# All expert weight tiles loaded in two halves of 1 MB

## The chip, the cores and the metric

The program runs on one core of one Trainium2 chip. The metric is the device time of one execution in microseconds (us). The kernel before takes 1499.81 us, the median of three runs (1498.01 to 1502.18). TensorE multiplies, VectorE, ScalarE and GpSimd work beside it, and SyncE does nothing here but wait and issue DMAs, which 16 DMA engines carry out.

## The reference, cut to what matters

One decoder block over 1024 tokens of width 1024, in float32: adaLN, gated linear attention and differential attention, their merge, and then a mixture of experts. Each token goes to 2 of 32 experts, and the tokens are sorted by expert into blocks of 128 rows:

```python
def expert_block(args):
    xi, e = args
    return (jax.nn.silu(xi @ w1[e]) * (xi @ w3[e])) @ w2[e]
yb = lax.map(expert_block, (xb, block_e)).reshape(P, D)
out = jnp.zeros((T + 1, D), h.dtype).at[slot_tok].add(yb)[:T]
```

w1 and w3 are 1024x512, w2 is 512x1024, so each expert has three weight tiles of 2 MB, and the stage reads 96 of them (192 MB in all).

## The kernel before, in words

Everything up to the merged residual is done by about 950 us; the last third of the time is the expert stage, and the change is in it alone.

**Blocks and passes.** There are 22 blocks of 128 rows, in the order `TURN`. A block is four groups of 32 rows, and each group belongs to one expert (`QUADS`), so a block needs the tiles of one expert or of two. A block has three passes on TensorE, w = 0 (w1), 1 (w3) and 2 (w2): `up(n)` (line 1395 on) does the first two, and `down(n)` the third. In a pass the weights are the moving operand, 128x512 at a time. An up pass goes through its tile in eight steps k of 512 columns, a down pass in four steps of 1024; each goes from the first half of the tile to the second. From block 3 on the order is: transpose the hidden rows of block n-1, `up(n)`, transpose the rows of block n+1, `down(n-1)`. `PASSES` (line 53) is this order.

**Buffers.** A tile fills one of ten buffers of 16 KB in each partition (`ew`, line 328: parts of HT, R1, R3, R4, which the profile names R, and WK). `BUF` says which buffer a tile (w, r) goes to, and `FREED_BY` which pass has to be done with the buffer first. Ten tiles are loaded ahead; `LATE` lists the other 86 in the order in which they are loaded.

**Loads.** SyncE goes through that list in one loop (lines 574 to 580) and issues each load when the pass named by `FREED_BY` has freed the buffer. All go to one DMA queue. A tile in `HALVED` (line 73) is loaded by two DMAs of 1 MB, the lower half of each partition's row by `load_lo` (line 513) and the upper by `load_hi` (line 518): the lower one waits only until the old tile's first half has been used, and each half counts on a semaphore of its own (`ew_ld`, `in_ld`). Any other tile is loaded by `load_ew` (line 511) as one DMA of 2 MB, once all of the old tile has been used. The two tiles of the last pass (lines 583 to 594) are loaded as halves, the upper half in two quarters.

**Waits on TensorE.** At step k = 0 a pass waits for `ew_ld` of each tile that it uses, and, for a tile in `HALVED`, in the middle of the pass (k = 4 in an up pass, k = 2 in a down pass) for `in_ld` (lines 1410 to 1412 and 1455 to 1457):

```python
if k == 0:
    e.wait_ge(ew_ld[BUF[w, r]], 16 * LOAD_NO[w, r])
if k == 4 and (w, r) in HALVED:
    e.wait_ge(in_ld[BUF[w, r]], HI_BASE[BUF[w, r]] + 16 * HI_NO[w, r])
```

GpSimd meanwhile gathers the rows of coming blocks from HBM and adds finished rows to the output by indirect DMAs; they go to a queue of their own (q0) on the same 16 DMA engines, the loads to q1.

Of the kernel before, what the change touches and what calls it, by code (L numbers as in the profile page):

```python
# [54 lines left out]
BUF = {(0, 1): 0, (1, 1): 1, (0, 2): 2, (1, 2): 3, (2, 1): 4, (2, 2): 5, (0, 0): 6, (1, 0): 7, (2, 0): 8,  # L55
       (0, 3): 9}
# [13 lines left out]
LOADS = _n  # L70
assert len(set(QUADS[NB - 1])) == 2 and NB % 2 == 0 and TURN[NB - 1] >= NFB
LATE = list(FREED_BY)
HALVED = set(BUF) - set(LATE[12:-14])
HI_NO = {x: sum(BUF[y] == BUF[x] and y in HALVED for y in list(BUF)[:i + 1]) for i, x in enumerate(BUF)}
LAST = sorted(set(QUADS[NB - 1]))
assert [x for x in BUF][-2:] == [(2, r) for r in LAST] and set((2, r) for r in LAST) <= HALVED
HI_BASE = [160, 160, 160, 160, 32, 32, 256, 256, 80, 48]
# [44 lines left out]
def build(nc, io, out):  # L122

    with ExitStack() as ctx:
# [240 lines left out]
        def _(sp_):  # L365
# [139 lines left out]
            def load_ew(w, r, ex):  # L505
                if (w, r) in HALVED:
                    load_lo(w, r, ex)
                    load_hi(w, r, ex)
                else:
                    j = BUF[w, r]  # L510
                    e.dma_start((ew_down if w == 2 else ew_up)[j], (w1_v, w3_v, w2_v)[w][ex]).then_inc(ew_ld[j], 16)

            def load_lo(w, r, ex):
                j, n = BUF[w, r], 2 if w == 2 else 4
                e.dma_start((ew_down if w == 2 else ew_up)[j][:, 0:n, :],
                            (w1_v, w3_v, w2_v)[w][ex][:, 0:n, :]).then_inc(ew_ld[j], 16)
# [57 lines left out]
            for w, r in list(BUF)[NPRE:-2]:  # L574
                ex = expert_of(r)
                used, b = FREED_BY[w, r]
                for half, load in ((0, load_lo), (1, load_hi)) if (w, r) in HALVED else ((1, load_ew),):
                    if used == 2:
# [198 lines left out]
        def _(e):  # L777
# [620 lines left out]
            def up(n, u):  # L1398
# [5 lines left out]
                for w in range(2):  # L1404
                    for k in range(KT):
                        if n <= 1 and w == 0:
                            e.wait_ge(s["m_eva" if k >= 4 else "m_evd"], 4 * n + 2 + k % 4)
                        for r in sorted(set(q)):
# [4 lines that stand above are left out]
# [21 lines left out]
            def down(n):  # L1434
# [17 lines left out]
                for k in range(4) if n < NB - 1 else []:  # L1452
                    for r in sorted(set(q)):
                        if k == 0:
                            e.wait_ge(ew_ld[BUF[2, r]], 16 * LOAD_NO[2, r])
                        if k == 2 and (2, r) in HALVED:
                            e.wait_ge(in_ld[BUF[2, r]], HI_BASE[BUF[2, r]] + 16 * HI_NO[2, r])
# [1294 lines left out]
```

## Time and profile before

| what | value |
|---|---|
| median of three runs | 1499.81 us |
| the profiled execution's own time | 1502.34 us |
| its span, first to last instruction | 1500.6 us |
| TensorE busy | 1451.3 us, 97% |
| mean granted TensorE clock | 0.993 of full |
| loads of 2048 KB by line 511 | 60, issued from 1048.8 to 1382.2 us |
| bytes read from HBM | 277.47 MB |

The profile's rows name an engine, a line of the kernel, the operation and what it writes and reads, with counts and times. Line 779 is the helper through which nearly all matmuls go. A DMA share of 1.00 means that all 16 DMA engines are busy; values a little above come from packets that overlap. The landing of a DMA is the last of the 16 engines' increments of its semaphore.

### The profile page before, as it was taken

What the parts mean: (1) busy time and instruction counts of PE and PEld (TensorE: products, weight loads), DVE (VectorE), ACT (ScalarE), POOL (GpSimd) and SP (SyncE); (2) the same over time, 40 slices, a digit from 0 to 9 for tenths busy, and PEclk for the clock granted to TensorE, in tenths of its full rate; (3) what the DMA queues carried; (4) which work ended last, traced back from release to release, by engine and by line L of the source; (5) the groups of instructions that cost most, each with busy time, mean ns of one, the idle gap of its engine ahead of it and who ended that gap; (6) DMA issues with size and microseconds to landing.
All of it is one profiled execution on the core that took longest, in us unless ns stands there. A gap on an engine that the chain in (4) does not pass through costs nothing. (4 is left out here: it accounts for less than half of the span.)

```text
span 1500.6 us, 20824 instructions
## 1 busy us (share of the span) xinstructions
PE 1451.3 (97%) x8338; PEld 706.0 (47%) x8338; DVE 580.6 (39%) x1186; ACT 339.9 (23%) x674; POOL 109.4 (7%) x142
## 2 busy tenths in 40 slices
PE   7999999999999999999999999999998899999996
PEld 3444456887876555444444444543332233333332
DVE  4497444646474237322222455661111011111111
ACT  3513332333236333111111122311110011111110
POOL 2000000000000000000000001001111111111111
PEclk9999999999999999999999999999999999999999
DMA  9790100000012110211121842599999999999994
GB/s 355 256 354 1 64 1 1 29 29 29 29 57 57 29 28 1 56 42 42 42 98 49 327 155 111 210 349 403 417 406 418 401 366 378 405 416 405 405 413 163
DMA packets 80280, 292.48 MB, mean 195 GB/s; under 512 B 13408, under 2 KB 42302, under 8 KB 61505
## 3 DMA queue, kind: packets, MB, share of 16 engines
q1 hardware_dynamic: 73634, 274.51, 46.6%
q0 software_dynamic: 6560, 16.77, 4.4%
q8 instruction: 61, 1.00, 0.3%
q14 instruction: 25, 0.20, 0.0%
HBM read 277.47 MB, written 20.09 MB: 198 GB/s over the span
## 5 line engine op out<-in xcount | busy, mean ns | idle before, releaser
L779 PE MATMUL PS<-R 128*32 128x512 f32 (+6 forms) x3965 | 785.1, 566 | 22.7 <-DMA R<-in_ada_w 9.4
L779 PEld LDWEIGHTS PS<-R 128*32 128x32 f32 (+3 forms) x3965 | 291.4, 132 | 400.2 <-issue 372.2
L779 PE MATMUL PS<-HT,R 128*32 128x512 f32 (+2 forms) x1424 | 340.3, 599 | 3.8 <-DMA HT<-in_expert_w 2.2
L1903 DVE TENSOR_TENSOR R<-R,PS 128x512 f32<-128x512 f32 x131 | 95.6, 746 | 472.8 <-PE PS L779 472.8
L779 PE MATMUL PS<-R,HT 128*128 128x512 f32 (+1 forms) x672 | 235.4, 506 | 3.1 <-ACT R L1526 1.5
L779 PEld LDWEIGHTS PS<-HT,R 128*32 128x32 f32 (+1 forms) x1424 | 113.4, 128 | 149.0 <-issue 148.1
L779 PEld LDWEIGHTS PS<-R,HT 128*128 128x128 f32 x672 | 125.7, 191 | 94.2 <-issue 81.4
L1526 ACT ACTIVATE R<-PS 128x512 f32<-128x512 f32 (+4 forms) x119 | 71.3, 610 | 430.8 <-PE PS L779 295.6
L779 PE MATMUL PS<-WK,R 128*32 128x512 f32 (+1 forms) x464 | 107.9, 601 | 0.0
L1911 DVE SCALAR_TENSOR_TENSOR R<-PS,R,gate 128x1024 f32<-128x1024 f32 (+1 forms) x23 | 28.5, 1238 | 129.8 <-PE PS L779 123.3
L737 POOL DMA_INDIRECT out_rows<-R x36 | 52.3, 1453 | 303.0 <-DVE R L1911 160.6
L1526 ACT ACTIVATE R<-PS,att_nm 128x128 f32<-128x128 f32 (+7 forms) x64 | 46.8, 736 | 108.8 <-DVE att_nm L1907 108.8
L1526 ACT ACTIVATE R<-PS,S,A 128x128 f32<-128x128 f32 x92 | 34.4, 456 | 159.0 <-PE PS L1348 159.0
L1903 DVE TENSOR_TENSOR R<-R 128x512 f32<-128x512 f32 (+13 forms) x95 | 59.2, 638 | 19.1 <-PE PS L779 16.3
L1526 ACT ACT_TABLE_LOAD x30 | 38.5, 1283 | 96.1 <-PE PS L779 93.6
L1526 ACT ACTIVATE R<-R 128x512 f32<-128x512 f32 (+7 forms) x49 | 31.8, 655 | 104.3 <-DVE R L1903 100.3
L1526 ACT ACTIVATE WK<-R 128x128 f32<-128x128 f32 (+2 forms) x56 | 34.2, 611 | 80.5 <-DVE R L1903 77.4
L2122 DVE TENSOR_REDUCE att_mx<-PS 128x2 f32<-128x256 f32 (+7 forms) x32 | 43.3, 1354 | 20.6 <-PE PS L779 20.4
L1526 ACT ACTIVATE WK<-PS 128x512 f32<-128x512 f32 (+9 forms) x50 | 30.6, 611 | 87.3 <-PE PS L935 48.7
L1911 DVE SCALAR_TENSOR_TENSOR R<-R,cact 128x2048 f32<-128x2048 f32 (+1 forms) x23 | 46.6, 2026 | 3.0 <-DMA R<-in_ada_w 0.6
L779 PE MATMUL PS<-R,gate 128*128 128x256 f32 (+1 forms) x224 | 47.1, 366 | 0.0
L779 PE MATMUL PS<-R,WK 128*128 128x128 f32 (+1 forms) x352 | 44.6, 279 | 2.1 <-DVE R L1907 1.6
(263 smaller groups left out, 851.8 us busy)
## 6 DMA issues: line engine op xcount, KB each, us to landing
R<-in_expert_w SPq DMA_DIRECT2D x36, 2048.0 KB
R<-in_expert_w SPq DMA_DIRECT2D x46, 1024.0 KB, 15.6
HT<-in_expert_w SPq DMA_DIRECT2D x17, 2048.0 KB, 21.8
HT<-in_expert_w SPq DMA_DIRECT2D x18, 1024.0 KB, 12.5
R<-in_ada_w SPq DMA_DIRECT2D x16, 1024.0 KB, 7.0
WK<-in_expert_w SPq DMA_DIRECT2D x7, 2048.0 KB
R<-in_w_in SPq DMA_DIRECT2D x24, 512.0 KB, 3.9
R<-in_ada_w SPq DMA_DIRECT2D x16, 512.0 KB, 10.7
```

Source lines behind the costliest of these rows:

```text
L737: e.indirect_dma_start(out, bass.IndirectOffsetOnAxis(idx, 0), rows_out, None, compute_op=ALU.add, bounds_check=T - 1, oob_is_err=False).t ...
L779: return nc.tensor.matmul(o, l, r, start=a, stop=z)
L1526: return nc.scalar.activation(o, i, f, **kw)
L1903: return v.tensor_tensor(o, a, b, op)
L1911: return v.scalar_tensor_tensor(out=o, in0=a, scalar=c, in1=b, op0=op0, op1=op1)
L2122: att(v.tensor_reduce(att_mx[:, i % 2, :], score_v[:, :, 0:(i + 1) * P], AX.X, ALU.max))
```

## The change

`HALVED` leaves out `LATE[12:-14]`, 60 tiles, in the kernel before. Now it is all tiles:

```diff
 LATE = list(FREED_BY)
-HALVED = set(BUF) - set(LATE[12:-14])
+HALVED = set(BUF)
 HI_NO = {x: sum(BUF[y] == BUF[x] and y in HALVED for y in list(BUF)[:i + 1]) for i, x in enumerate(BUF)}
```

Each of the 60 tiles is then loaded by the loop through `load_lo` and `load_hi` instead of `load_ew`:

```python
for half, load in ((0, load_lo), (1, load_hi)) if (w, r) in HALVED else ((1, load_ew),):
    if used == 2:
        e.wait_ge(s["m2_mm"], 2 * b + half + 2)
    else:
        e.wait_ge(s["m1_mm"], 4 * b + 2 * used + half + 1)
    load(w, r, ex)
```

and `up` and `down` wait for the two halves of these tiles separately.

## Rows read from the trace of the kernel before

**Rows 1.** The page: busy tenths of the DMA engines in 40 slices.

```profile
DMA  9790100000012110211121842599999999999994
```

**Rows 2.** Waits of TensorE for expert tiles: total us, times, longest.

```profile
PE PS L779 <- DMA R<-in_expert_w: 7.5, 4, 4.5
PE PS L779 <- DMA WK<-in_expert_w: 4.0, 1, 4.0
PE PS L779 <- DMA HT<-in_expert_w: 2.2, 1, 2.2
```

**Rows 3.** Windows: length, busy time by engine, granted clock, DMA share, GB/s.

```profile
1000.00:1061.00 61.00, 59.36 (x539) 21.59 (x540) 15.21 (x37) 7.50 (x17) 8.85 (x7) 1.00 1.02 413
1061.00:1200.00 139.00, 126.11 (x1100) 42.12 (x1096) 17.63 (x30) 14.08 (x31) 18.22 (x14) 0.96 1.01 409
1200.00:1250.00 50.00, 50.00 (x456) 16.62 (x452) 9.30 (x17) 6.89 (x16) 7.52 (x6) 1.00 0.96 358
1250.00:1395.00 145.00, 145.00 (x1320) 47.05 (x1316) 22.48 (x37) 16.77 (x37) 23.50 (x18) 1.00 1.01 408
1395.00:1465.00 70.00, 70.00 (x638) 22.46 (x628) 10.79 (x19) 8.09 (x18) 9.42 (x7) 1.00 1.02 406
1465.00:1490.00 25.00, 23.26 (x205) 8.04 (x202) 4.93 (x9) 1.19 (x2) 2.98 (x2) 1.00 0.59 205
```

**Rows 4.** Timeline of TensorE at its three long waits: start, length, work.

```profile
1130.92 0.62 PE L779 MATMUL PS<-R 128*32 128x512 f32 x2 [3.98 <-DMA WK<-in_expert_w]
1141.90 8.34 PE L779 MATMUL PS<-HT,R 128*32 128x512 f32 x60 [2.21 <-DMA HT<-in_expert_w]
1193.30 8.77 PE L779 MATMUL PS<-R 128*32 128x512 f32 x64 [4.53 <-DMA R<-in_expert_w]
```

**Rows 5.** Windows right behind the first long wait and a short one.

```profile
1131.00:1136.00 5.00, 5.00 (x32) 1.63 (x35) 0.00 (x0) 0.00 (x0) 0.00 (x0) 0.66 1.03 395
1465.00:1470.00 5.00, 4.21 (x44) 1.60 (x44) 0.00 (x0) 0.60 (x1) 1.42 (x1) 1.00 0.94 369
```

**Rows 6.** Line 511, the whole loads, with issue to landing.

```profile
L511 SPq DMA_DIRECT2D R<-in_expert_w x36: 332/333/342, 1048.8 to 1376.4; - x36
DMA to landing us min/median/max: 15.5/21.8/31.5
```

**Rows 7.** HT tiles, loads issued 1095 to 1115 us.

```profile
L511 SPq DMA_DIRECT2D HT<-in_expert_w x2: 332/332/333, 1102.7 to 1110.3; - x2
DMA to landing us min/median/max: 31.5/31.5/31.5
```

**Rows 8.** Queue of the loads, 1061 to 1200 us, whole loads: packets, MB, share.

```profile
q1 hardware_dynamic: 3583, 52.12, 88.2%
```

**Rows 9.** Queue of the loads, 1250 to 1395 us, whole loads: packets, MB, share.

```profile
q1 hardware_dynamic: 3708, 53.98, 87.7%
```

**Rows 10.** Queue of the loads, 1415 to 1460 us, halves: packets, MB, share.

```profile
q1 hardware_dynamic: 2428, 17.69, 93.9%
```

**Rows 11.** Queue of the loads, 1430 to 1450 us, halves: packets, MB, share.

```profile
q1 hardware_dynamic: 1126, 8.18, 97.5%
```

**Rows 12.** Timeline of TensorE in the last passes.

```profile
1465.83 0.62 PE L779 MATMUL PS<-HT,R 128*32 128x512 f32 x2 [0.79 <-DMA R<-in_expert_w]
1473.25 7.07 PE L779 MATMUL PS<-R 128*32 128x512 f32 x64
1481.78 9.14 PE L779 MATMUL PS<-R 128*32 128x512 f32 x68 [0.87 <-ACT R L1526]
```

**Rows 13.** Line 592, the last two quarter loads.

```profile
L592 SPq DMA_DIRECT2D R<-in_expert_w x2: 1967/2578/3189, 1459.2 to 1461.4; - x2
DMA to landing us min/median/max: 23.5/24.0/24.4
```

**Rows 14.** Line 520, an upper half with an almost empty queue.

```profile
DMA to landing us min/median/max: 7.9/7.9/7.9
```

**Rows 15.** Timeline of SyncE: issues of the last loads.

```profile
1452.46 12.08 SPq L592 DMA_DIRECT2D R<-in_expert_w  x4
```


## The prediction

> **What bounds the kernel now.** I read the page first, then the windows of the expert stage, then the waits and the timeline of TensorE at the places that the windows pointed to, and last the load queue's share. The page says that TensorE is busy nearly all the time, which looks as if loads could not matter. The slices of the DMA engines say otherwise: from about 1000 us on they read 9 to the end [rows 1]. The windows put both beside each other [rows 3]. From 1000 to 1465 us the DMA share is 1.01 or 1.02, but for 1200 to 1250 with 0.96. TensorE is full from 1200 to 1465, and loses 12.9 us (139.00 - 126.11) between 1061 and 1200. So two resources are full at once, and in each stretch one has to ask which of them is late for the other.
>
> Between 1061 and 1200 it is the loads. TensorE's waits for expert tiles are 13.7 us in all (7.5 + 4.0 + 2.2) [rows 2], and three of them, 3.98, 2.21 and 4.53 us, make 10.7 of it [rows 4]. One can be followed: an HT tile issued at 1110.3 us lands 31.5 us later, at 1141.8, and the pass that waited starts at 1141.9 [rows 4, 7]. Its buffer had been free for 31 us; the tile stood in the queue. A whole load takes about 5 us of the 16 engines (below), and even the least delay from issue to landing is 15.5 us [rows 6]. The waits therefore end when the queue gets to the tile, not when a buffer comes free. Behind the first long wait the granted clock is 0.66 over 5 us: about 3.4 us at 1.2 GHz instead of 2.4 (0.34 x 5 x 2), which costs 1.7 us. Behind the 0.79 us wait at 1465 it stays at 1.00 [rows 5].
>
> At the end it is the loads again. The second-last up pass starts at 1465.83 after 0.79 us of waiting for a tile, and from there on TensorE runs through its last passes with only a fixed wait of 0.87 us for ScalarE [rows 12]. The last quarter load is issued at 1461.4 and lands 23.5 us later, at 1484.9 [rows 13]. The pass that began at 1481.78 needs it for its last quarter, at about 1481.8 + 3/4 x 6.9 = 1486.9: 2.0 us to spare. So the wait at 1465 is the tight one, and whatever makes the queue later there moves the end by as much.
>
> **The change part by part.**
>
> *Issues.* 60 DMAs of 2 MB [36 of them in rows 6] become 120 of 1 MB. SyncE spends 0.33 us on an issue [rows 6], so 20 us more, spread over 330 us in which it does nothing else: cost nothing while the queue is 15 us or more deep. The last four issues took 12 us together [rows 15]: in the stretch of halves SyncE is held up at issue. The queue then has work, so I cost that at nothing too; were that cover gone, an issue 2 us late would be 2 us at the end.
>
> *The lower half goes out earlier*, by the 3.4 us of half a pass (7.07 us for 64 instructions in rows 12, halved). In a queue at least 15 us deep this moves no landing: nothing. It counts only where engines are idle: 0.04 x 50 = 2.0 us between 1200 and 1250 [rows 3]. Ends: 0 and -2.0 - 3.4 = -5.4 us at the tail. I take 0, since the engines that I see idle need not be the late one of the 16.
>
> *A pass may start on its lower half.* That is what shortens waits. The upper half takes half a load, 2.5 us, and is needed 3.4 us after the start, so it is there in time. At each long wait TensorE could start 2.5 us sooner than now. These are not added up: each wait ends at a landing time of a full queue, so being early at one only makes the next longer. What is left behind the wait at 1193 is 2.5 us less the queue's own lateness there.
>
> *The price of two for one.* From 1061 to 1200 the queue moved 52.12 MB in 0.882 x 139 us, 2.352 us per MB, or 4.93 us for a tile of 2.097 MB [rows 8]; from 1250 to 1395 it comes to 4.94 [rows 9]. The same for halves, 1415 to 1460: 0.939 x 45 / 17.69 = 2.389 us per MB, 5.01 us a tile [rows 10]; 1430 to 1450: 5.00 [rows 11]. So a tile in halves takes 0.07 us longer (0.06 to 0.08). Over 60 tiles 4.2 us (3.6 to 4.8). By 1200 some 25 tiles have gone through (52.12 / 2.097), 1.7 us, so the gain at 1193 shrinks to 0.8 us.
>
> *The tail.* The tile that the pass at 1465.83 waits for lands 4.2 us later, and the pass starts at 1470.0. TensorE gets there within a microsecond or so of its old time, so it waits up to 5 us (0.8 + 4.2) there or in a pass or two before. Waits of 2.2 to 4.5 us had the half clock behind them, one of 0.8 did not [rows 4, 5]. Ends for this: 0 and two dips, 3.4 us; I take one, 1.7 us, as the wait is nearest to those of rows 4. All later passes follow back to back, and the last quarter moves with the rest.
>
> *TensorE's added waits*, one or two in the middle of a pass. Passes on halved tiles, at the tail, take 7.07 us for 64 instructions [rows 12], and the stretch from 1395 on has no idle time at all [rows 3]: nothing.
>
> Sum: 4.2 + 1.7 = 5.9 us. Against the profiled execution's own 1502.34 us that is 1508.2. This execution was 2.5 us above the median of 1499.81, so I put the change on the median: 1505.7 us.
>
> *A rule that speaks louder against the change.* An upper half that met an almost empty queue landed 7.9 us after issue [rows 14], while halves in the full queue need only 2.5 us of it each. The Trainium skill, page "DMA: Bandwidth & Descriptors", has each DMA cost about 2.0 us fixed plus its bytes, and 1 MB reach 78% of the peak where 16 MB reach 97% (section "Bandwidth"). Were that fixed part paid one after the other, 60 more DMAs would be an estimated 120 us by that page. By that rule the trace does not agree: the halves' queue moves 8.18 MB in 20 us, so the fixed part is latency beside other transfers.
>
> **The rivals.**
>
> *The lateness is taken up on the way.* Between 1200 and 1250 the engines have 2.0 us to spare, so what the queue lost before that is made good and only the tiles loaded after 1250 count: 53.98 / 2.097 = 26 tiles [rows 9] at 0.07, 1.8 us, with no further dip, as the wait at the tail stays near 2.5 us or is split: 1501.6 us. For it: the 0.96. Against it: a pass waits for the last of 16 engines, and 15.5 us of least delay says that this one was never empty.
>
> *Faster: the lower halves' lead reaches the tail.* In the same place, 1200 to 1250, the idle 2.0 us are filled and the queue is fed 3.4 us earlier, so that it ends 5.4 us earlier, less 1.8 us for the 26 tiles behind it: -3.6 us, and with the wait of 0.8 us at 1465 gone too, -4.4: 1495.4 us. It decides from the point where the tile of the pass at 1465.83 lands before 1465. For it: TensorE loses 12.9 us before 1200, so there is something to win. Against it: the depth of the queue.
>
> *Each DMA pays its fixed part in series.* 7.9 - 2.5 = 5.4 us by 60 would be 324 us, 1824 us. The cadence of the halves excludes it.
>
> *Nothing moves*: the price is an artefact of four windows; 1500 us.
>
> **How the numbers follow.** No change is anything within 0.3%, 4.5 us, which a measurement of this kernel can hardly tell. Forecast 48%: with one dip 5.3 to 6.5 us, slower, and without it 3.6 to 4.8, about on the line; I give it 0.37 slower, 0.11 same. Taken up on the way 24%, same. The lead reaches the tail 18%: 0.10 faster, 0.08 same. Series 1%, slower. Nothing moves 9%: 0.07 same, 0.02 slower (more dips or held-up issues). Sums: faster 0.10, same 0.50, slower 0.40. The forecast's own range, with 3.6 us and no dip up to 4.8 us and two dips, is 1503.4 to 1508.0. To hold 8 in 10 it is widened to the lead's case below and a little above two dips: 1496 to 1509.
>
> **What would show it.** The price: the queue's share per MB from 1061 to 1395 at 2.38 or 2.39 us instead of 2.35. The shorter waits: the long wait near 1193 ends within 1 to 2 us before its old time, with TensorE's loss between 1061 and 1200 still above 10 us. The tail: a wait of 3 to 5 us for a tile in the passes between 1413 and 1470, half clock behind it, and the last quarter landing near 1489. I am wrong if that quarter lands at 1485 or before, if the price per MB is that of whole loads, or if waits for tiles appear between 1200 and 1395.

## The result, and the profile after

The changed kernel takes 1504.36 us, the median of 15 runs (1502.24 to 1508.06), against 1500.51 (1498.01 to 1504.12) for the kernel before in the same series. The ratio is 1.0028, 95% interval 1.0021 to 1.0035: 4.2 us slower, 3.2 to 5.3 (the two medians differ by 3.9). The profiled execution took 1503.82 us, with a span of 1502.1.

The windows of the expert stage, as in [rows 3]: length, busy time of TensorE, of its weight loads, of VectorE, ScalarE and GpSimd, granted clock, DMA share, GB/s.

```profile
1000.00:1061.00 61.00, 59.57 (x540) 21.60 (x544) 14.52 (x35) 6.91 (x16) 8.86 (x7) 1.00 1.02 412
1061.00:1200.00 139.00, 125.77 (x1124) 42.04 (x1120) 19.12 (x33) 14.57 (x33) 18.23 (x14) 0.99 1.02 405
1200.00:1250.00 50.00, 50.00 (x460) 16.07 (x454) 7.85 (x15) 6.45 (x15) 7.52 (x6) 1.00 1.01 389
1250.00:1395.00 145.00, 145.00 (x1320) 47.05 (x1316) 22.48 (x37) 17.41 (x38) 23.53 (x18) 1.00 1.02 405
1395.00:1465.00 70.00, 66.65 (x604) 21.50 (x596) 10.77 (x19) 8.11 (x18) 9.75 (x8) 1.00 1.01 402
1465.00:1490.00 25.00, 23.61 (x198) 7.92 (x198) 3.90 (x8) 0.60 (x1) 2.67 (x2) 0.93 0.52 180
```

Three things are to be seen. TensorE still loses 13.2 us between 1061 and 1200. The DMA share between 1200 and 1250 has gone from 0.96 to 1.01: the engines are no longer short of work there (two more profiles of before, below, have 0.99 and 0.98). And TensorE, which was full from 1395 to 1465, now loses 3.35 us there.

TensorE's waits for expert tiles, as in [rows 2]: total us, times, longest.

```profile
PE PS L779 <- DMA R<-in_expert_w: 7.6, 2, 4.0
PE PS L779 <- DMA HT<-in_expert_w: 6.6, 3, 4.0
PE PS L779 <- DMA WK<-in_expert_w: 2.8, 1, 2.8
```

They were 13.7 us and are 17.0; two more profiles of before have 13.1 and 11.6 us, and a second one of the changed kernel 15.6. The timeline of TensorE shows where, as in [rows 4, 12]: start, length, work, and in brackets the idle time before it.

```profile
1126.72 0.62 PE L779 MATMUL PS<-R 128*32 128x512 f32 x2 [2.77 <-DMA WK<-in_expert_w]
1137.78 7.36 PE L779 MATMUL PS<-HT,R 128*32 128x512 f32 x64 [3.98 <-DMA HT<-in_expert_w]
1178.66 7.07 PE L779 MATMUL PS<-HT,R 128*32 128x512 f32 x64 [2.44 <-DMA HT<-in_expert_w]
1189.70 8.77 PE L779 MATMUL PS<-R 128*32 128x512 f32 x64 [3.96 <-DMA R<-in_expert_w]
...
1465.52 0.62 PE L779 MATMUL PS<-HT,R 128*32 128x512 f32 x2 [3.68 <-DMA R<-in_expert_w]
...
1483.17 9.14 PE L779 MATMUL PS<-R 128*32 128x512 f32 x68 [0.87 <-ACT R L1526]
```

The waits before 1200 end 3.6 to 4.2 us earlier than before (1193.30 to 1189.70, 1130.92 to 1126.72), but most of that is not the change's: 0.8 us is the stage's own earlier start in this execution, and more is the lateness of this one profile of before. Measured from the end of the stage's first half pass, the wait near 1190 ends at 222.0 and 221.3 us in two profiles of the changed kernel, and at 224.8, 222.5 and 223.0 in three of before: 1.8 us earlier by the means, 1.1 without the first profile.

The pass at 1465 is the last up pass (w3 of the last block): its end is the last increment that up passes give, and two down passes follow it. The prediction and the expectations call it the second-last up pass. Its wait ends at almost the same time (1465.83 to 1465.52), but is 3.68 us long instead of 0.79. Behind it the clock fell, which it had not in [rows 5]; the window right behind it:

```profile
1465.00:1470.00 5.00, 4.48 (x28) 1.54 (x32) 0.00 (x0) 0.00 (x0) 1.10 (x1) 0.68 0.85 320
```

And so the pass that began at 1481.78 begins at 1483.17: from the start of the last up pass to the start of the last pass it is 17.65 us, and was 15.95. The queue of the loads, as in [rows 8, 9], from 1061 to 1200 and from 1250 to 1395 us: packets, MB, share of the 16 engines' time.

```profile
q1 hardware_dynamic: 7078, 51.54, 88.6%
...
q1 hardware_dynamic: 7366, 53.64, 88.4%
```

0.886 x 139 / 51.54 is 2.39 us per MB, in the second window the same: 5.01 us for a tile where whole loads took 4.93 and 4.94.

### The profile page after: what moved, and what is told of

The parts are those of the page before. It is cut to its first block and busy times, and to the rows that moved or that the text cites. A ratio compares the mean times of both kernels' runs of the same rounds, so it can differ in the third digit from the quotient of the medians.

```text
span 1502.1 us, 21039 instructions
## 1 busy us (share of the span) xinstructions
PE 1449.8 (97%) x8338; PEld 706.2 (47%) x8338; DVE 580.7 (39%) x1186; ACT 340.4 (23%) x674; POOL 109.5 (7%) x142
## 5 line engine op out<-in xcount | busy, mean ns | idle before, releaser
L779 PE MATMUL PS<-HT,R 128*32 128x512 f32 (+2 forms) x1424 | 340.7, 596 | 10.2 <-DMA HT<-in_expert_w 6.4
```

The costliest lines, as they stand in the source:

```text
L779: return nc.tensor.matmul(o, l, r, start=a, stop=z)
```

## The experiments

One measure runs through them: the semaphore records of the trace give the end of the stage's first half pass (968.49 us in the first profile of before) and the landing of the last quarter load. Their distance says how late the queue is at the end, free of what comes ahead of the stage. From there to the end of the last matmul pass it took 4.0 us in the first profile of before. The sum of the two is the length of the stage: 520.4, 519.6 and 517.6 us in before, 522.6 and 522.4 in the changed kernel. Each of these numbers is from one execution. All ratios are to the kernel before, run beside each.

| kernel | ratio, 95% interval | us over before | first half pass to last landing | last landing to last pass |
|---|---|---|---|---|
| before, three profiles | | | 516.4, 513.5, 513.8 | 4.0, 6.1, 3.8 |
| changed, two profiles | 1.0028, 1.0021 to 1.0035 | 4.2 | 516.3, 516.1 | 6.3, 6.3 |
| halves in front only | 1.0017, 1.0007 to 1.0027 | 2.6 | 514.7 | 4.7 |
| halves behind only | 1.0014, 1.0005 to 1.0024 | 2.1 | 515.0 | 3.8 |
| two DMAs only | 1.0033, 1.0021 to 1.0045 | 5.0 | 517.2 | 4.6 |
| changed, wait filled | 1.0021, 1.0012 to 1.0030 | 3.2 | 517.3 | 4.6 |
| by partitions, 0 to 63 and 64 to 127 | one run 1675.80 us, five 1748 to 1756 | 176, and 248 to 256 | 764.0 | 6.5 |
| by even and odd partitions | 1.0008, 0.9996 to 1.0019 | 1.2 | 514.4 | 4.0 |
| quarters | 1.0068, 1.0050 to 1.0085 | 10.2 | 524.2 | 4.3 |
| whole from the start | 1.0003, 0.9993 to 1.0014 | 0.5 | 515.5 | 4.0 |
| before, wait filled | 1.0008, 0.9997 to 1.0019 | 1.2 | 514.0 | 6.2 |

**The changed kernel once more.** No edit.

> The changed kernel as it is, for a second profile. Theory A (the queue: halves cost 0.07 us a tile on the late one of the 16 engines, which counts from where the queue last ran low, about 1240 us, so 29 tiles and some 2 us at the last passes) and theory B (the clock: TensorE waits less before 1200 us, comes earlier to the last passes, waits longer there and then runs at half clock for 3.4 us, 1.7 us of cost) together give 3.7 us over before. Both expect here 1504 us, a wait of 3 to 5 us for a tile between 1413 and 1470 us and a dip of the clock behind it. If the dip is missing in this profile and the time is the same, B falls.

Ratio 1.0028 (1.0018 to 1.0038). The dip is there again, at 1466.7 us by the clock records, and the distance from landing to last pass is 6.3 us again.

**Front and back.** `HALVED` with the 31 tiles in front, or with the 29 behind.

```diff
-HALVED = set(BUF)
+HALVED = set(BUF) - set(LATE[43:-14])    # front halves
+HALVED = set(BUF) - set(LATE[12:43])     # back halves
```

> Halves for the 31 tiles LATE[12:43], loaded up to about 1240 us, whole loads for the 29 behind them. Theory A: nothing of the price is left at the end, within 0.5 us of before. Theory B: TensorE still comes earlier to the last passes and waits longer there, so the dip is there: 1.7 us slower than before. A third way, that the earlier start on lower halves is kept: 2 us faster than before.

> Halves for the 29 tiles LATE[43:-14] only. Theory A: the last loads land 2 us later, so 2.0 us slower than before, and 3.7 with a dip if the wait of 0.8 us grows beyond 2. Theory B alone: TensorE comes to the last passes as in the kernel before, so no dip and no change.

Front 2.6 us slower (1.1 to 4.1), back 2.1 (0.8 to 3.6). The back's time is as theory A had it, but its one profile is of an execution 2.5 us below its median and does not show the late end: the last quarter lands at 515.0, 0.4 later than the mean of before, and TensorE does not wait at the last up pass. The front is not within 0.5 us of before, and its interval takes in the 1.7 of theory B; its profile has the longer wait but not the half clock behind it:

```profile
1465.02 0.62 PE L779 MATMUL PS<-HT,R 128*32 128x512 f32 x2 [3.20 <-DMA R<-in_expert_w]
```

The landing there is 514.7, among those of before, so in this execution the front's cost is not that the queue is late at the end. Whether it is the dip, in other executions than the profiled one, is not shown. A gain of 2 us is excluded.

**Two DMAs, and nothing gained by them.** In the loop both halves wait for the whole buffer, and a pass waits for both at k = 0:

```diff
+MID = set(LATE[12:-14])
+                    last_half = 1 if (w, r) in MID else half
-                        e.wait_ge(s["m2_mm"], 2 * b + half + 2)
+                        e.wait_ge(s["m2_mm"], 2 * b + last_half + 2)
...
+                            if k == 0 and (w, r) in MID:
+                                e.wait_ge(in_ld[BUF[w, r]], HI_BASE[BUF[w, r]] + 16 * HI_NO[w, r])
```

> The 60 tiles go in two DMAs of 1 MB, but both wait until the whole buffer is free and a pass waits for both before it starts: the price of two DMAs without either gain. Theory A: the queue is as late as in the changed kernel, 2 us at the end, and the long waits before 1200 us are those of before plus up to 2 us: 2 to 3 us slower than before. Theory B: TensorE gains nothing before 1200 us, so there is no longer wait at the end and no dip: same as before. If it is 4 us slower, the whole price of the change is the number of DMAs.

5.0 us slower (3.2 to 6.8). The last quarter lands at 517.2. So the price is there without the gains. The gains of the change, the earlier start of loads and passes, would be worth 0.8 us by the difference, but the two intervals overlap. Its profile has no dip behind a wait of 2.47 us at the last up pass.

**The wait filled.** Matmuls of no use ahead of the last up pass, in the changed kernel 12 and in the kernel before 6:

```diff
+                    if n == NB - 1 and w == 1:
+                        keep_warm(12)
```

> The changed kernel with 12 small matmuls of no use (identity by identity, into the bank that the next pass overwrites) ahead of the second-last up pass, where TensorE otherwise waits 3.7 us for a tile. They take about as long as the wait. Theory B (the clock): no half clock behind it, so 1.7 us faster than the changed kernel, some 2.4 us over before. Theory A alone (the landing of the tile sets the end, and the dip is made good in the wait for ScalarE or GpSimd behind it): no difference from the changed kernel, 4.2 us over before.

3.2 us over before (1.8 to 4.5), 1.0 less than the changed kernel, with intervals that overlap. The timeline of TensorE in it, two rows:

```profile
1460.43 2.94 PE L779 MATMUL PS<-ident 128*128 128x128 f32 x24
1464.43 0.62 PE L779 MATMUL PS<-HT,R 128*32 128x512 f32 x2 [1.05 <-DMA R<-in_expert_w]
```

The clock did not fall there, and from the start of this pass to the start of the last one (1480.38) it took 15.95 us, as in the kernel before, where both profiles of the changed kernel took 17.65: the 1.7 us of the dip. The halves in front and the two DMAs, whose waits of 3.20 and 2.47 us had no dip behind them, took 15.95 as well. The profiles show the step; the times are as it would have them, but do not prove it. The length of a wait did not settle whether a dip followed: of the waits in the changed kernel's first profile the one of 3.98 us had none, and one of 2.21 us in the kernel before had one (1142.2 us by the clock records).

> The kernel before with 6 small matmuls of no use (some 1.5 us) ahead of the second-last up pass. One of the two profiles of before had half clock behind the wait there, one had not. If B holds and the dip comes in about half of the executions, 0.5 to 1 us faster than before; if the matmuls come too late or delay the pass, up to 1 us slower.

1.2 us slower than before (-0.5 to 2.9), so no gain. Its timeline says why:

```profile
1462.86 1.60 PE L779 MATMUL PS<-ident 128*128 128x128 f32 x12
1464.39 0.62 PE L779 MATMUL PS<-HT,R 128*32 128x512 f32 x2
```

No wait was left behind the 1.60 us: in this execution the tile was there when TensorE came, and the filling delayed the pass. In the kernel before, TensorE and the queue reach this place within a microsecond or two of each other.

**More profiles of before.** No edit.

> The kernel before, one more profile: its first one had the load queue 1.8 us later from the first tiles on than all profiles since, measured from the end of the first half pass of the stage. If that was chance, this one has the last quarter landing about 514.6 us behind that point instead of 516.4, and the changed kernel's 516.2 is then 1.6 us late, as theory A has it; if it is again 516.4, the queue of the changed kernel is not late at all.

> A third profile of the kernel before. The last quarter landed 516.4 and 513.5 us behind the first half pass in the two so far, 516.3, 516.1 and 517.3 in the three with all 60 tiles halved. A third value near 514 makes the halves' queue 1 to 2 us late at the end, one near 516.4 leaves it open.

513.5 and 513.8, so the first profile's 516.4 was the odd one. In the third TensorE did not wait at the last up pass at all. The second one shows that the dip is no property of the changed kernel alone; its row at the pass in question, with 1.07 us for what takes 0.62 at full clock (17.45 us from there to the last pass):

```profile
1463.70 1.07 PE L779 MATMUL PS<-HT,R 128*32 128x512 f32 x2 [2.53 <-DMA R<-in_expert_w]
```

**What the price is of: the other cut.** The 60 tiles in two DMAs cut by partitions, with rows of 16 KB, waits as in the run with two DMAs only (shown is the edit of `load_lo`; `load_hi` has `[64:P]`):

```diff
+                if (w, r) in MID:
+                    e.dma_start((ew_down if w == 2 else ew_up)[j][0:64],
+                                (w1_v, w3_v, w2_v)[w][ex][0:64]).then_inc(ew_ld[j], 16)
+                    return
...
```

> As the run with two DMAs only, but the 60 tiles are cut by partitions, 0 to 63 and 64 to 127, so that each row stays 16 KB long: as many DMAs, as many bytes in each, half as many rows in each. If the price of 0.07 us a tile is that of 8 KB rows, the queue moves 2.35 us per MB as with whole loads, and the time is within 1 us of before. If it is the price of a second DMA, the rate is 2.39 and it is 4 to 5 us slower, as with two DMAs by columns.

Neither: of six executions one took 1675.80 us and the others 1748.09 to 1755.57. The profile is of one at 1754.03; what set the one at 1675.80 apart was not followed, but it too is 176 us over before. Its queue from 1061 to 1200 us, and the windows of that stretch:

```profile
q1 hardware_dynamic: 2259, 29.54, 90.7%
...
1061.00:1200.00 139.00, 83.30 (x660) 26.34 (x652) 10.57 (x18) 8.70 (x19) 12.96 (x10) 0.82 1.01 234
```

The engines are as busy as ever, and move 234 GB/s instead of 409; a MB takes 0.907 x 139 / 29.54 = 4.27 us of them instead of 2.35. The same cut into even and odd partitions (`[0:P:2]` and `[1:P:2]` in place of `[0:64]` and `[64:P]`):

> As the run with two DMAs only, the 60 tiles cut by even and odd partitions: rows stay 16 KB, and each DMA covers all of the partitions' range. The cut into 0 to 63 and 64 to 127 halved the queue's rate; if that was because one DMA of it writes to one half of the memory's partitions, this one runs at full rate. Then it tells apart what the halves cost: near before (within 1.5 us) if the price is the 8 KB rows, 4 to 5 us slower if it is a second DMA. If the rate is halved here too, the rows of 16 KB in a 64-row DMA are at fault and nothing is told of the price.

Full rate, and 1.2 us over before (-0.6 to 2.9). Its queue from 1061 to 1200, and for comparison that of the run with two DMAs by columns:

```profile
q1 hardware_dynamic: 3955, 51.83, 87.8%
```

```profile
q1 hardware_dynamic: 7063, 51.43, 88.4%
```

2.355 us per MB against 2.389: the rate of whole loads with two DMAs a tile. The price is in the 8 KB rows, and not in the second DMA. The two kernels issue as many DMAs of the same size at the same places and wait alike, and differ by 3.8 us, with intervals that do not touch (-0.6 to 2.9, 3.2 to 6.8).

**The dose.** Four DMAs of 512 KB with 4 KB rows for each of the 60 tiles, two on each semaphore (shown is `load_lo`; the counts that are waited for grow with them):

```diff
+                if (w, r) in MID:
+                    for c in (slice(0, n // 2), slice(n // 2, n)):
+                        e.dma_start((ew_down if w == 2 else ew_up)[j][:, c, :],
+                                    (w1_v, w3_v, w2_v)[w][ex][:, c, :]).then_inc(ew_ld[j], 16)
+                    return
...
```

> The 60 tiles in four DMAs of 512 KB with 4 KB rows, two quarters per semaphore, otherwise as the changed kernel. In the traces a row of 16 KB takes an engine 615 ns, two of 8 KB 624 and four of 4 KB about 638 (159.5 each), with 9 ns for each DMA's semaphore. A whole tile is then 4.93 us, in halves 5.01, in quarters 5.14: 0.2 us a tile over whole, 12 us over before if the price is paid by every tile (A, as the runs with the front and the back half say), 6 us if only by those behind 1240 us, and 4 us, as the changed kernel, if it is not the queue.

10.2 us slower (7.5 to 12.8). The queue from 1061 to 1200:

```profile
q1 hardware_dynamic: 13731, 50.01, 89.7%
```

0.897 x 139 / 50.01 = 2.493 us per MB, 5.23 a tile, 0.30 over a whole load. Packets overlap more here, though (the DMA share of this window is 1.03, not 1.01), so the busy time overstates the price: by the MB that the queue moved in the 139 us (50.01, and 52.12, 52.00 and 51.97 in the profiles of before) a tile took 0.23 us longer. Paid by all 60 tiles that would be 14 us; the last quarter landed 524.2 us behind the first half pass, 9.6 later than the mean of before (514.6).

**Where the lateness arises.** The semaphore records give the landing of every tile, so one can see it grow. The table has landings from the end of the first half pass, less their mean in the four profiles that load as the kernel before does (before three times, and before with the wait filled), in us and averaged over groups of the 60 tiles. The 31st of them lands at about 1240 us.

| profile | tiles 1 to 3 | 29 to 31 | 32 to 36 | 53 to 60 | last quarter |
|---|---|---|---|---|---|
| before, three | 1.5, -0.7, -0.2 | 1.8, -0.6, -0.4 | 2.6, -0.9, -0.7 | 2.0, -0.7, -0.8 | 2.0, -0.9, -0.6 |
| changed, two | -0.2, -0.6 | 2.3, 1.6 | 1.6, 0.9 | 2.5, 2.2 | 1.9, 1.6 |
| changed, wait filled | 0.3 | 2.5 | 1.7 | 3.4 | 2.9 |
| two DMAs only | -0.2 | 1.7 | 1.9 | 3.2 | 2.8 |
| halves in front only | -0.6 | 1.7 | 0.8 | 0.6 | 0.2 |
| halves behind only | -0.4 | -0.5 | -0.9 | 0.5 | 0.6 |
| by even and odd partitions | -0.6 | -0.2 | -0.2 | -0.2 | -0.1 |
| quarters | 0.9 | 6.6 | 6.5 | 10.7 | 9.8 |

The quarters pay all along: 5.7 us over the 28 tiles between the first two groups and 4.2 over the 22 between the next two, 0.20 and 0.19 us a tile. The halves pay wherever they are, in front only, behind only, or all along. Where the lower halves go out early as well (changed, filled, front), some 0.7 to 0.9 us is taken back between the 31st and the 36th tile; where they are held back (two DMAs only) nothing is, and in the quarters 0.1. The profiles of before move by -0.3 to 0.8 us at the same place, so this is read from profiles side by side and not proved. In the kernels with all 60 in rows of 8 KB another 0.4 to 0.6 us goes between the 60th tile and the last quarter; why was not followed.

**The other way.** `HALVED = set(BUF) - set(LATE[:-14])`, 12 tiles more whole than in the kernel before.

> The other way: the 12 tiles that the kernel before still loads in halves from 990 us on (LATE[0:12]) go whole too. Theory A with the measured price, 0.07 us a tile wherever it is: 0.8 us faster than before. Against it stands the earlier start of the lower halves where the queue is almost empty (about 990 us): if that counts, 1 to 3 us slower.

0.5 us slower (-1.1 to 2.1): no difference shown, and no version that beats the kernel before was found.

## Why the prediction was right, and where not

The forecast was 1505.7 us, 5.9 over before; measured are 4.2. The direction and the bound were right: the loads' queue and the clock behind the last long wait. Its chance of 0.50 was for no change within 0.3%, which it took for what a measurement can hardly tell; 0.28% is just inside, and the interval of 0.21% to 0.35% does tell it from none. The passes followed as it had them: from the end of the last up pass to the end of the last pass every profile named here took 15.95 us.

*The price of two for one: right.* 0.07 us a tile was read from halves at the tail of the kernel before [rows 10, 11]; the changed kernel's rows give 5.01 us against 4.93. That it is the length of the rows, the prediction did not say, and the even and odd cut shows it.

*That all 60 tiles' price is there at the end: too large.* This is the term of the sum that was mis-sized. 4.2 us were forecast, the last quarter "near 1489"; it landed at 1483.9, and "at 1485 or before" was the prediction's own sign of being wrong. Against three profiles of before the landings of the four kernels with all 60 tiles in rows of 8 KB (516.3, 516.1, 517.3, 517.2, mean 516.7) are 2.1 us late; by their own growth from the first tiles on (table above) it is 2.1 to 3.0. With profiles of before that differ by 2.9 us among themselves, this is known to about 1 us. All 60 tiles do pay, as the quarters show. What was missed is in the main what is given back: some 0.7 us near 1240, and about 0.5 behind the 60th tile.

*The lower half goes out earlier: put at nothing, worth some 0.7 us, as far as the profiles tell.* Between 1200 and 1250 the queue runs a little low in the kernel before (share 0.96, 0.99 and 0.98 in its profiles) and not in the changed one (1.01), and there the landings catch up, only where the halves go out early. The rival "taken up on the way" had this mechanism, but not its size: it had all that was lost before 1250 made good, for 1.8 us at the end, and most of it was not. The argument held against it, that a pass waits for the last of 16 engines and that this one was never empty, rests on the least delay of 15.5 us [rows 6]. That is the least of the loads for which a landing is given there; over all 60 whole loads the semaphore records of the same profile have 11.9 us, still more than the 5 us of a load.

*The dip: right as a mechanism.* The wait of up to 5 us at the tail is 3.68 us, with half clock behind it (0.68 over 5 us), and the two profiles of the changed kernel both have it. But one of three profiles of before has it too. So of the 1.7 us only a part is the change's. The two parts close the account of the profiles: the last up pass starts 497.9 and 497.6 us behind the first half pass in the changed kernel and 497.3, 495.1 and 494.6 in before, 2.1 later by the means, and the dip in two of two profiles instead of one of three is 1.2 more. Together that is the 3.3 us by which the stage is longer (522.5 to 519.2 by the means). How often the dip comes in the executions that were not profiled is not known, and so how the 4.2 us of the times divide is an estimate from five profiles.

*The shorter waits give nothing at the end: right.* TensorE comes 1 to 2 us earlier through the wait at 1190 (0.8 were forecast), and then waits again at 1465, 3.68 and 3.89 us in the changed kernel against 0.79, 2.53 and none in before. This is the gain that the change was to bring, and it is given back there, and then costs the clock.

*Issues and added waits at nothing: no cost shown.* The run by even and odd partitions has as many issues and waits for both halves, and is 1.2 us (-0.6 to 2.9) over before.

*The rule on a fixed part for each DMA.* In the Trainium skill, page "DMA: Bandwidth & Descriptors", the 2.0 us stand in the section "Anatomy of one DMA — SWDGE (gpsimd) path", and they and the table of sizes in the section "Bandwidth" are for DMAs that GpSimd issues; the loads here are SyncE's. The quarters speak as loudly against paying it in series: 180 DMAs more, and 10.2 us.

*Open*: the front halves' 2.6 us, where in the one profile 0.8 us of lateness was left at the end and the queue landed among those of before.

## What to carry to other kernels

Where the load queue is full from one end of a stage to the other, splitting loads for an earlier start moves the waits and does not shorten the stage: look at the wait that ends last, and at whether TensorE or the queue is ahead there. A finer cut is paid by every tile that is cut, by the length of its rows; an earlier issue wins some of it back only where the queue had room, 0.7 us of it here. A wait that has grown can cost once more through the clock: 1.7 us behind one of 3.68 us here. And before two single profiles are compared, each kernel is to be profiled more than once.

## What the runs showed of the hardware

A load's cost grows as its rows get shorter, even at rows of several KB: 2.35 us of the 16 engines per MB with rows of 16 KB, 2.39 with 8 KB, 2.49 with 4 KB (the last somewhat overstated by packets that overlap; landings grew later by 0.19 to 0.20 us a tile with 4 KB rows).

A DMA of 1 MB into partitions 0 to 63, followed by one into 64 to 127, ran at 234 GB/s (in the profiled execution, 1754.03 us) where the same bytes by even and odd partitions ran at 407. The Trainium skill, page "DMA: Bandwidth & Descriptors", has 16 ports into SBUF as the limit (section "Bandwidth") and gives the even ones to engines that write partitions 0 to 63 and the odd ones to those of 64 to 127 (section "The descriptor swizzle"); a DMA into one half then has half of the ports. By that account the trace agrees: the rate is 0.57 of the full one, with the share of busy time unchanged at 1.01.

The last landing, measured from the stage's own start, differed by 2.9 us between three profiles of one kernel, more than the 2.1 us that the change makes of it. One pair of profiles (516.4 and 516.3) would have said that the queue was not late at all.
